# Re-ordering small pieces of VectorE and ScalarE work around the recurrence and the output projection of a hybrid RWKV-7 / mLSTM decoder trunk

## Chip, cores and metric

The kernel runs on one core of a Trainium2 chip. The metric is the device time of one execution in microseconds (us), inputs and outputs in device memory.

## What is computed

Two layers are applied to a prompt of 256 tokens and to 8 sample sequences of 8 tokens, 320 token columns in all, with the same weights. The reference's layer, cut to what matters:

```
def _layer(x, st, w):
    x = _layer_norm(ALPHA * x + 0.5 * _swiglu(x, wg1, wu1, wd1), ...)
    p = x @ w['w_in']                      # 1024 -> RWKV columns and mLSTM columns
    ya, shift, wkv = _rwkv7(p[..., :RWKV_COLS], ...)     # matrix-state recurrence, group norm, bonus, gate
    yb, conv, C, n, m = _mlstm(p[..., RWKV_COLS:], ...)  # conv + silu for q and k, chunked matrix memory
    mix = jnp.concatenate([ya, yb], axis=-1) @ w['w_out']
    x = _layer_norm(ALPHA * x + mix, ...)
    x = _layer_norm(ALPHA * x + 0.5 * _swiglu(x, wg2, wu2, wd2), ...)
```

In the RWKV half every chunk of 64 tokens gives `y = (y - mean) * rsqrt(var + eps)` over each head's 64 values, and then `(y * gn_g + gn_b + bonus) * g`.

## The kernel before, in words

Activations lie transposed: 1024 features are 8 tiles of 128 partitions by 320 columns. A weight is used in chunks of 128 x 1024 fp32 words (512 KB). SyncE loads a chunk into one of four slots of `raw`; ScalarE rounds it into `whi` (`split_hi`, L2101); VectorE writes the remainder into `wlo` (`split_lo`, L2217); TensorE makes three passes per 128 x 128 block (L1905 to L1907), so a chunk is 24 matmuls. `LOOK` is 3: the chunk for position p + 3 is split while position p is multiplied. `split_hi(q)` needs the slot's earlier user, position q - 4, to be finished (`used`), and the load of q + 4 into `raw` waits for `split_lo(q)`. Positions are numbered through the layer: `WI` is the first of the 30 chunks of `w_in`, `WO` the first of the 8 of `w_out`, `U2` (= `WO` + 8) the first of the second SwiGLU.

Each engine runs its own instruction stream, written out by hand; semaphores join them. Four places matter here.

*Input projection.* TensorE runs `in_tile(t)` for t = 0 to 29 and puts small products between them. One is `gate_columns`: 20 tiny matmuls into bank 4, which wait for `bonus_read`, that is, until VectorE's `bonus_terms` (L1275, in its iteration t == 20) has read banks 4 to 7. ScalarE's counterpart is `copy_gate_columns` (L975 to L980), with an Exp; from its iteration t = 23 on ScalarE computes Silu for the convolved q and k (`silu_of`, L922).

*Recurrence.* `recurrence` on TensorE, `vector_recurrence` and `scalar_recurrence` step through four chunks of 64 tokens. For chunk c VectorE copies u, updates the state (L1490, L1492) and pre-multiplies the decay (L1496). `head_spread(dve, slot(i))` (L1458 to L1468, six small dependent instructions with drains between) makes mean and variance of a finished chunk for the group norm; `slot(NPC)` is the samples' chunk. After the fourth chunk the square roots come from ScalarE (L1096), VectorE normalises (L1519, L1522), TensorE transposes the result back (`y_back`, L837) and the final state (L844), and VectorE forms `ya` (L1526 to L1533) and its remainder (`mix_lo`, L1451).

*Start of the output projection.* `first_mixes` runs the first three chunks of `w_out` together, 72 matmuls: first the four k-tiles of the mLSTM half, then the four of the RWKV half, each of which waits for `ya_split`. It starts once `lo_ready` shows that all three chunks are split.

*Rest of the output projection.* Five chunks follow. Per output tile p VectorE adds the residual (`residual`, L2224, the loop variable `mixed(p)`), ScalarE squares it (`squares`, L2106), and GpSimd adds z and its square of tiles 0 to 6 into running sums (`group_sums`, L2372). TensorE then sums both over partitions (L1969, L1976, L1978), and the layer norm follows. The next SwiGLU can start only behind it.

## Time and profile before

| what | value |
|---|---|
| device time, median of 3 runs | 1638.73 us (1636.58 to 1641.48) |
| the profiled execution: device time | 1636.58 us |
| the profiled execution: span from first to last instruction | 1634.5 us |
| mean granted TensorE clock | 0.965 of full |
| TensorE matmul busy | 1549.8 us, 95% |
| VectorE busy | 865.3 us, 53% |
| ScalarE busy | 665.4 us, 41% |
| GpSimd busy | 416.1 us, 25% |
| DMA moved | 197.75 MB, mean 121 GB/s |

Busy time is an average over stages with different limits. A matmul's shown duration overlaps its neighbours', so the distance between starts counts. An engine that shows idle time costs nothing unless another waits for it; the number in square brackets of a row is that idle time and what ended it.

### The profile page before, as it was taken

The page shows a single profiled execution, that of the slowest core. Times are in us where ns is not written, and L with a number is a line of the kernel's source. Part 1 is how long each engine was busy: PE and PEld are TensorE (multiplying, and loading weights), DVE is VectorE, ACT ScalarE, POOL GpSimd, SP SyncE. Part 2 cuts the span into 40 slices and gives each one's busy share as a digit, 9 for nine tenths or more (in the row PEclk, how much of TensorE's full clock was granted, in tenths as well). Part 3 has the DMA queues.
Part 4 walks back from the last instruction along what each step waited for, and adds up shares of the span by engine and source line. Part 5 has one row for each costly group of instructions (what it writes and reads, how often), then busy time and mean ns, then how long its engine had stood idle before and what let it go on. Part 6 is the DMA issues. An engine that isn't in the chain of part 4 may idle for free.

```text
span 1634.5 us, 34807 instructions
## 1 busy us (share of the span) xinstructions
PE 1549.8 (95%) x13868; PEld 1486.7 (91%) x13868; DVE 865.3 (53%) x1347; ACT 665.4 (41%) x1071; POOL 416.1 (25%) x427
## 2 busy tenths in 40 slices
PE   7999999999998899999899999999999998999994
PEld 7999998998977799999799999989978787999993
DVE  4444436686356764444464444366944577444334
ACT  4333235656432443333343333357563245333323
POOL 6222552013121432221052221020132324222011
PEclk9999999999997899999999999999999899999997
DMA  7455552442122555544354545434330443544420
GB/s 205 144 151 150 160 152 71 124 112 75 28 62 78 149 147 148 154 143 153 103 147 144 151 143 165 118 96 111 96 76 3 115 119 108 164 143 152 148 97 32
DMA packets 307200, 197.75 MB, mean 121 GB/s; under 512 B 7516, under 2 KB 282320, under 8 KB 307096
## 3 DMA queue, kind: packets, MB, share of 16 engines
q1 hardware_dynamic: 303512, 189.64, 39.9%
q0 software_dynamic: 3584, 6.62, 1.6%
q8 instruction: 77, 1.26, 0.3%
q14 instruction: 27, 0.22, 0.0%
HBM read 187.46 MB, written 8.78 MB: 120 GB/s over the span
## 4 chain that ended last, share of the span: by engine, by line
PE 89%; DVE 5%; ACT 3%; POOL 1%; DVEq 1%; issue 1%; DMA 0%; ACTq 0%; POOLq 0%
PE bank L1905 25%; PE bank L1907 24%; PE bank L1906 24%; PE bank L674 1%; PE bank L690 1%; PE bank L585 1%; PE bank L686 1%; PE bank L561 1%; PE bank L1976 1%; POOL xl L2349 1%; PE bank L423 1%; DVE x L2250 1%; PE bank L1978 1%; PE bank L433 1%; DVE z L2248 1%
## 5 line engine op out<-in xcount | busy, mean ns | idle before, releaser
L1905 PE MATMUL bank<-xh,whi 128*128 128x320 f32 x2016 | 632.8, 314 | 31.6 <-POOL xl L2379 24.7
L2217 DVE TENSOR_TENSOR wlo<-raw,whi 128x1024 fp32r<-128x1024 f32 x340 | 428.2, 1262 | 401.2 <-ACT whi L2101 400.5
L1906 PE MATMUL bank<-xl,whi 128*128 128x320 f32 x2016 | 628.5, 312 | 0.0
L1907 PE MATMUL bank<-xh,wlo 128*128 128x320 f32 x2016 | 628.2, 312 | 0.0
L2101 ACT ACTIVATE whi<-raw 128x1024 fp32r<-128x1024 f32 x340 | 359.2, 1060 | 573.9 <-PE bank L1907 569.4
L1905 PEld LDWEIGHTS bank<-xh,whi 128*128 128x128 f32 x2016 | 383.6, 190 | 38.4 <-issue 32.6
L1906 PEld LDWEIGHTS bank<-xl,whi 128*128 128x128 f32 x2016 | 383.8, 190 | 0.5
L1907 PEld LDWEIGHTS bank<-xh,wlo 128*128 128x128 f32 x2016 | 383.4, 190 | 0.0
L2359 POOL TENSOR_TENSOR hl<-scratch,hh 128x320 f32 x88 | 146.1, 1661 | 435.9 <-DVE scratch L2270 435.9
L1905 PE MATMUL bank<-hh,whi 128*128 (+1 forms) x704 | 218.4, 310 | 0.7 <-ACT vec L2137 0.7
L1907 PE MATMUL bank<-hh,wlo 128*128 (+1 forms) x704 | 217.2, 309 | 0.0
L1906 PE MATMUL bank<-hl,whi 128*128 (+1 forms) x704 | 217.2, 309 | 0.0
L1905 PEld LDWEIGHTS bank<-hh,whi 128*128 128x128 f32 x704 | 132.3, 188 | 1.3 <-ACT vec L2137 1.0
L1906 PEld LDWEIGHTS bank<-hl,whi 128*128 128x128 f32 x704 | 132.3, 188 | 0.3
L1907 PEld LDWEIGHTS bank<-hh,wlo 128*128 128x128 f32 x704 | 132.3, 188 | 0.0
L2269 DVE TENSOR_TENSOR hh<-scratch,bank 128x320 f32 (+1 forms) x88 | 42.9, 488 | 121.4 <-PE bank L1907 118.8
L2379 POOL TENSOR_TENSOR xl<-x,xh 128x320 fp32r<-128x320 f32 x48 | 46.8, 974 | 200.0 <-DVE x L2250 200.0
L1066 ACT ACTIVATE z<-bank 128x512 f32<-128x512 f32 (+1 forms) x54 | 27.8, 515 | 93.0 <-PE bank L690 92.4
L391 POOL TENSOR_TENSOR gbias<-ones 1x1 f32<-1x1 f32 x10 | 13.9, 1391 | 195.5 <-DVE scratch L1203 133.5
L2119 ACT ACTIVATE xh<-z,vec 128x320 fp32r<-128x320 f32 x48 | 31.4, 655 | 43.6 <-DVE z L2246 43.6
L2270 DVE TENSOR_TENSOR scratch<-scratch,bank 128x320 f32<-128x320 f32 x88 | 42.3, 481 | 0.0
L2106 ACT ACTIVATE scratch<-z 128x320 f32<-128x320 f32 x48 | 20.4, 470 | 53.2 <-DVE z L2224 53.2
(363 smaller groups left out, 1568.0 us busy)
## 6 DMA issues: line engine op xcount, KB each, us to landing
raw<-in_ffn_wg SPq DMA_DIRECT2D x88, 512.0 KB, 3.8
raw<-in_ffn_wu SPq DMA_DIRECT2D x88, 512.0 KB, 3.8
raw<-in_ffn_wd SPq DMA_DIRECT2D x88, 512.0 KB, 3.6
raw<-in_w_in SPq DMA_DIRECT2D x60, 512.0 KB, 3.8
raw<-in_w_out SPq DMA_DIRECT2D x16, 512.0 KB, 5.4
raw<-in_state_C SPq DMA_DIRECT2D x8, 512.0 KB, 6.5
out_s_C<-raw SPq DMA_DIRECT2D x8, 512.0 KB, 3.5
ring<-in_state_wkv POOLq DMA_DIRECT2D x2, 1024.0 KB, 8.5
```

What stands on the lines that cost most here:

```text
L1066: act.activation(xx[:, c, lo:hi, :, :].rearrange("p x j s -> p (x j s)"), bank[2 + n % 2][:, lo * NJ * CH:hi * NJ * CH], ACT.Copy).then_in ...
L1905: pe.matmul(out, w_hi, hi, start=start, stop=False)
L1906: pe.matmul(out, w_hi, lo, start=False, stop=False)
L1907: return pe.matmul(out, w_lo, hi, start=False, stop=stop)
L2101: act.activation(whi[:, slot, :], raw[:, slot, :], ACT.Copy).then_inc(hi_ready.sem, 1)
L2106: act.activation(sq[:, o, :], z[:, o, :], ACT.Square).then_inc(sq_ready.sem, 1)
L2119: act.activation(xh[:, o, :], z[:, o, :], ACT.Identity, scale=g, bias=b).then_inc(xh_ready.sem, 1)
L2217: dve.tensor_tensor(wlo[:, slot, :], raw[:, slot, :], whi[:, slot, :].bitcast(F32), ALU.subtract).then_inc(lo_ready.sem, 1)
L2269: dve.tensor_tensor(out, silu[:, s, :], bank[d % RS][:, 0:T], ALU.mult)
L2270: dve.tensor_tensor(hval[:, s, :], silu[:, s, :], bank[d % RS][:, 0:T], ALU.mult).then_inc(up_done.sem, 1)
L2359: pool.tensor_tensor(at(hl), hval[:, k % 2, :], at(hh).bitcast(F32), ALU.subtract).then_inc(hl_done.sem, 1)
L2379: pool.tensor_tensor(xl[:, o, :], x[:, o, :], xh[:, o, :].bitcast(F32), ALU.subtract).then_inc(x_ready.sem, 1)
```

## The change

Four orders are altered; no instruction is added or dropped by hand. In `vector_recurrence` the `head_spread` of slot 1 goes from ahead of the third state update to behind it, and that of the samples goes from ahead of the fourth state update to behind the chunk loop. The three `split_lo` of the first `w_out` chunks go ahead of the normalisation. `gate_columns` and `copy_gate_columns` go from t == 24 to t == 22. In the output projection both streams become a plain loop over the eight chunks: ScalarE `split_hi(p + 3)` then `squares(p)`, VectorE `split_lo(p + 3)` then `residual(p)`; before, the first three residuals and squares stood together, and from the fourth on each residual stood ahead of its split on VectorE.

```diff
--- before.py
+++ after.py
@@ -1479,11 +1479,6 @@
                 if c == 2:
                     dve.wait_ge(samples_mm.sem, samples_mm.by(L, 3))
                     dve.tensor_copy(uv[PART[0], NPC, :, 0, :], heads4(bank[3])[PART[0]]).then_inc(us_ready.sem, 1)
-                    dve.wait_ge(y_ready.sem, y_ready.by(L, 2))
-                    head_spread(dve, slot(1))
-                if c == 3:
-                    dve.wait_ge(ys_ready.sem, ys_ready.by(L, 1))
-                    head_spread(dve, slot(NPC))
                 dve.wait_ge(s_mm.sem, s_mm.by(L, c + 1))
                 if c == 0:
                     dve.wait_ge(ends_left.sem, ends_left.by(L, 32))
@@ -1506,13 +1501,19 @@
                     dve.wait_ge(samples_mm.sem, samples_mm.by(L, 2))
                     tt(rsb_s[:, :, :], heads4(bank[3]), yr[:, slot(NPC), :, :], ALU.add).then_inc(rs_ready.sem, 1)
                 if c == 2:
+                    dve.wait_ge(y_ready.sem, y_ready.by(L, 2))
+                    head_spread(dve, slot(1))
                     dve.wait_ge(yb_hi.sem, yb_hi.by(L, 1))
                     tt(xl[:, NJ:KT, :], og[:, :, :], xh[:, NJ:KT, :].bitcast(F32), ALU.subtract).then_inc(
                         yb_split.sem, 1)
+            dve.wait_ge(ys_ready.sem, ys_ready.by(L, 1))
+            head_spread(dve, slot(NPC))
             dve.wait_ge(y_ready.sem, y_ready.by(L, 3))
             head_spread(dve, slot(2)).then_inc(gvar_ready.sem, 1)
             dve.wait_ge(y_ready.sem, y_ready.by(L, NPC))
             head_spread(dve, slot(3)).then_inc(gvar_ready.sem, 1)
+            for n in range(LOOK):
+                split_lo(WO + n)
             for part, (first, n) in enumerate(((0, NPC), (NPC, 1))):
                 dve.wait_ge(gsd_ready.sem, gsd_ready.by(L, part + 1))
                 sd = gnst[:, 1, first * NJ:(first + n) * NJ]
@@ -1520,8 +1521,6 @@
                 dve.drain()
                 ys = yr[:, first:first + n, :, :].rearrange("p c j v -> p (c j) v")
                 tt(ys, ys, bcast(sd.rearrange("p (n o) -> p n o", o=1), 2, NA), ALU.mult).then_inc(yn_ready.sem, 1)
-            for n in range(LOOK):
-                split_lo(WO + n)
             dve.wait_ge(y_back.sem, y_back.by(L, 1))
             stt(out=ya[:, 0, :], in0=bank[0][:, 0:T], scalar=col(V_GG, 0), in1=bonus[:, 0, :], op0=ALU.mult,
                 op1=ALU.add)
@@ -2061,7 +2060,7 @@
                         key_norms(pe, L)
                     if t == 15:
                         bonus_sums(pe, L)
-                    if t == 24:
+                    if t == 22:
                         gate_columns(pe, L)
                     in_tile(t)
                 tensor_mixers(pe, L)
@@ -2182,17 +2181,13 @@
                         logarithms(act, L)
                     if t == 17:
                         second_exponents(act, L)
-                    if t == 24:
+                    if t == 22:
                         copy_gate_columns(act, L)
                 scalar_mixers(act, L, split_hi)
 
-                split_hi(WO + LOOK)
-                split_hi(WO + LOOK + 1)
-                squares(0, LOOK, 1)
-                split_hi(WO + LOOK + 2)
-                for p in range(LOOK, KT):
-                    split_hi(WO + p + LOOK)
-                    squares(p, p + 1, 1)
+                for p in range(WO, WO + KT):
+                    split_hi(p + LOOK)
+                    squares(p - WO, p - WO + 1, 1)
                 layer_norm(1)
                 ffn(U2, 1, 2, range(NPOS, NPOS + LOOK) if L + 1 < DEPTH else [])
             for n, (_, rows) in enumerate(TT):
@@ -2323,17 +2318,9 @@
                         conv(dve, L, t - 20)
                 vector_mixers(dve, L, split_lo)
 
-                def mixed(p):
-                    residual(p, p + 1, 1, 1.0 / ALPHA, WO_BANKS[p % 4], lambda o: WO + o + 1)
-
-                split_lo(WO + LOOK)
-                for p in range(LOOK):
-                    mixed(p)
-                split_lo(WO + LOOK + 1)
-                split_lo(WO + LOOK + 2)
-                for p in range(LOOK, KT):
-                    mixed(p)
-                    split_lo(WO + p + LOOK)
+                for p in range(WO, WO + KT):
+                    split_lo(p + LOOK)
+                    residual(p - WO, p - WO + 1, 1, 1.0 / ALPHA, WO_BANKS[(p - WO) % 4], lambda o: WO + o + 1)
                 layer_norm(1)
                 ffn(U2, 1, 2, range(NPOS, NPOS + LOOK) if L + 1 < DEPTH else [])
             for n, (_, rows) in enumerate(TT):
```

## Rows read from the trace of the kernel before

**Rows 1.** The page's chain that ended last, by engine, share of the span.

```profile
PE 89%; DVE 5%; ACT 3%; POOL 1%; DVEq 1%; issue 1%; DMA 0%; ACTq 0%; POOLq 0%
```

**Rows 2.** Timeline, layer one, input projection: start us, duration us, engine, instruction.

```profile
357.62 0.31 PE L1905 MATMUL bank<-xh,whi 128*128 128x320 f32 x1
...
360.37 1.68 DVE L1275 TENSOR_TENSOR scratch<-bank,scratch 128x320 f32<-128x320 f32 x4
...
364.75 0.49 PE L423 MATMUL bank<-ident,scratch 32*128 32x32 f32 x3
```

**Rows 3.** Timeline, layer two, the same place.

```profile
1159.89 1.68 DVE L1275 TENSOR_TENSOR scratch<-bank,scratch 128x320 f32<-128x320 f32 x4
...
1164.65 0.49 PE L423 MATMUL bank<-ident,scratch 32*128 32x32 f32 x3
```

**Rows 4.** Timeline of ScalarE, layer one, around copy_gate_columns.

```profile
372.95 1.28 ACT L980 ACT_TABLE_LOAD   x1
...
375.62 1.28 ACT L922 ACT_TABLE_LOAD   x1
```

**Rows 5.** Timeline of VectorE, layer one, end of the recurrence.

```profile
509.31 0.42 DVE L1492 TENSOR_TENSOR scratch<-scratch,bank 128x256 f32<-128x256 f32 x1 [1.01 <-PE bank L816]
...
512.93 1.49 DVE L1510 TENSOR_TENSOR xl<-scratch,xh 128x1280 fp32r<-128x1280 f32 x1 [2.69 <-ACT xh L1090]
...
518.24 0.42 DVE L1492 TENSOR_TENSOR scratch<-scratch,bank 128x256 f32<-128x256 f32 x1
...
520.89 0.41 DVE L1458 TENSOR_REDUCE scratch<-scratch 128x4 f32<-128x256 f32 x1
...
523.19 0.24 DVE L1519 RECIPROCAL scratch<-scratch 128x16 f32<-128x16 f32 x1
...
525.24 3.49 DVE L2217 TENSOR_TENSOR wlo<-raw,whi 128x1024 fp32r<-128x1024 f32 x3
```

**Rows 6.** Timeline of TensorE, the same stretch.

```profile
517.51 0.69 PE L816 MATMUL bank<-scratch 128*64 128x64 f32 x16
...
524.88 2.55 PE L837 MATMUL bank<-ident,scratch 64*64 64x64 f32 x80 [1.44 <-DVE scratch L1522]
...
528.88 0.39 PE L1905 MATMUL bank<-xh,whi 128*128 128x320 f32 x1 [0.98 <-DVE wlo L2217]
```

**Rows 7.** Timeline, layer one, output projection: VectorE, ScalarE and GpSimd.

```profile
538.83 1.37 DVE L2224 SCALAR_TENSOR_TENSOR z<-bank,x 128x320 f32<-128x320 f32 x3 [2.20 <-PE bank L1907]
...
539.85 0.88 POOL L2372 TENSOR_TENSOR scratch<-z 128x320 f32<-128x320 f32 x1 [7.70 <-DVE z L2224]
...
540.12 1.69 DVE L2217 TENSOR_TENSOR wlo<-raw,whi 128x1024 fp32r<-128x1024 f32 x1
...
546.34 0.88 POOL L2372 TENSOR_TENSOR scratch<-scratch,z 128x320 f32<-128x320 f32 x1 [0.15 <-issue]
...
547.16 1.22 DVE L2217 TENSOR_TENSOR wlo<-raw,whi 128x1024 fp32r<-128x1024 f32 x1
547.28 0.47 ACT L2106 ACTIVATE scratch<-z 128x320 f32<-128x320 f32 x1 [1.78 <-DVE z L2224]
...
547.65 1.05 ACT L2101 ACTIVATE whi<-raw 128x1024 fp32r<-128x1024 f32 x1
...
557.31 0.49 DVE L2224 SCALAR_TENSOR_TENSOR z<-bank,x 128x320 f32<-128x320 f32 x1 [1.90 <-PE bank L1907]
```

**Rows 8.** Timeline of TensorE: first matmul behind layer one's second norm.

```profile
566.75 0.61 PE L1905 MATMUL bank<-xh,whi 128*128 128x320 f32 x1 [7.10 <-POOL xl L2379]
```

**Rows 9.** Windows: busy us (x instructions) per engine, granted clock, DMA share, GB/s.

```profile
366.90:370.80 3.90, 3.90 (x17) 3.90 (x17) 3.60 (x7) 1.98 (x6) 0.00 (x0) 0.56 0.60 156
566.80:572.10 5.30, 5.30 (x20) 5.30 (x21) 4.97 (x10) 1.50 (x3) 2.45 (x3) 0.50 0.00 0
815.20:817.90 2.70, 2.70 (x10) 2.70 (x11) 2.54 (x6) 0.66 (x1) 0.98 (x1) 0.50 0.02 6
1167.00:1171.00 4.00, 4.00 (x29) 4.00 (x29) 3.70 (x7) 1.98 (x6) 0.00 (x0) 1.00 0.55 152
```

## The prediction, made before the changed kernel was timed

> **What bounds the kernel now.** I read the page's chain that ended last first: 89% of it is TensorE [rows 1], so only what makes TensorE wait, or slows it, can cost or gain. Then I went to the places the diff touches, in the timelines of all engines, once in layer one and once in layer two, 799.3 us later. They look alike to 0.1 us, so each term counts twice. In the input projection the reader is to see when VectorE finishes `bonus_terms` and where TensorE is at that time [rows 2, 3]. At the end of the recurrence, that VectorE has no pause from 518.24 on and TensorE waits for it twice, 1.44 and 0.98 us [rows 5, 6]. In the output projection, that TensorE's chunks are ready well ahead and VectorE and ScalarE wait for TensorE [rows 7]. Last, which clock TensorE gets after a pause [rows 8, 9]. Three edits each put something late in front of TensorE, as follows.
>
> **The move to t == 22.** `gate_columns` starts at 364.75 in layer one [rows 2]. It would now stand two chunks earlier, 48 matmuls of which the first starts at 357.62 (7.13 us, so 3.5 us per chunk). It waits for `bonus_read`, given by the last of four VectorE instructions that run from 360.37 for 1.68 us: 362.05. VectorE is in its own backlog there, in iteration 20 while TensorE is at 22, and nothing in the diff makes it earlier. TensorE stands still for 362.05 - 357.62 = 4.4 us. Behind it in its queue are chunks 22 to 29 and all of the mixers. In layer two 1164.65 - 7.13 = 1157.52, and 1159.89 + 1.68 = 1161.57: 4.05 us [rows 3]. Sum **+8.5 us**. Nothing makes it up later: every chunk and every following product comes behind in the same queue. Below nothing it can't go by these rows, as long as TensorE reaches t = 22 at the same time as now.
>
> The same move takes Exp out from between Silus. ScalarE loads a table of 1.28 us for the Exp [rows 4] and one more for the next Silu; at t == 22 the last function was an Exp and neither is needed, 2.6 us per layer. I cost it at nothing: no wait of TensorE in this stretch is for ScalarE, and it stays covered as long as ScalarE's Silu results are ahead of TensorE, which now comes 4.4 us later. The Trainium skill, ScalarE: Activation LUTs, section What ACT_TABLE_LOAD costs, puts a switch at 2.66 us, with a drain behind the load. By that estimate ScalarE would save 5.3 us per layer, and this is the rule that speaks for the change. It would only alter the rival below in which ScalarE paces.
>
> **End of the recurrence.** The third state update starts at 509.31 after 1.01 us of waiting for TensorE, so the `head_spread` ahead of it delayed nothing [rows 5]. Behind the update, at about 510.2, it takes 2.3 us (520.89 to 523.19 is one) and ends at 512.5, inside the pause that now ends at 512.93: no cost, no gain. The samples' `head_spread` is different. The fourth update starts at 518.24, when TensorE's product ends (517.51 + 0.69 = 518.20 [rows 6]), so that `head_spread` is entirely under a wait now. Moved behind the loop it stands in the unbroken VectorE chain: +2.3 us, and its old place becomes idle. Then the three splits (3.49 us) go ahead of the normalisation. VectorE after the change: last `head_spread` ends at 523.19 + 2.30 = 525.49; splits to 528.98; TensorE may transpose 1.69 us later (524.88 - 523.19), at 530.67; its 96 small matmuls took 524.88 to 528.88 - 0.98 = 527.90, 3.02 us, so the first mix starts at 533.69 instead of 528.88 [rows 5, 6]. That is +4.8 us. The splits are then long ready, so the old wait of 0.98 us is gone, already in the sum. Late next would be `ya`, whose first piece VectorE starts right behind the transposes; but TensorE first has 36 matmuls of the mLSTM half, 5.3 us at 3.5 us per 24, and before the change `ya` began only at 528.73, at the same distance to TensorE. No cost. Queued loads are untouched: the splits that free `raw` end at 528.98 instead of 528.73. Sum over both layers **+9.6 us**. Bounds: 2 x 2.5 if only the wait for the transposes moved with the samples' `head_spread`, 2 x 5.8 if both steps add without the 0.98.
>
> **The loop of the output projection.** Now the streams read ScalarE: hi(p+3), square(p); VectorE: lo(p+3), residual(p). square(p) needs residual(p), residual(p) stands behind lo(p+3), lo(p+3) needs hi(p+3), and hi(p+3) stands behind square(p-1). That is one ring, and both engines go round it in turn, one engine idle while the other works. A round is residual 0.49, ScalarE's square until the next may start 0.37 (547.28 to 547.65), hi 1.05, lo 1.22: 3.13 us [rows 7], less than a chunk's 3.5. But there are seven rounds from residual 0 to residual 7, and they start only when chunk 0 is done, which is at the end of `first_mixes`, with chunks 0, 1 and 2 together; TensorE has only five chunks left then. Before, the last residual started 557.31 - 538.83 = 18.5 us after the first. GpSimd lengthens the round: behind each residual from the second on it adds z and its square, 0.88 + 0.15 + 0.88 us [rows 7]. A split that started at 540.12, while GpSimd's add of 539.85 ran until 540.73, ended at 541.81, 1.08 us behind that add. So in a round the adds run until 0.49 + 1.91 = 2.40, and the split ends at 3.48. Seven rounds: 3.13 + 6 x 3.48 = 24.0 us, +5.5 us per layer, **+11.0 us**. Between 7 x 3.13 = 21.9 (+3.4) without any hindrance and 7 x 3.60 = 25.2 (+6.7) with the longest split of these rows, 1.69, each time. Chunks 4 to 7 still get their splits in time: lo(4) ends about 2.5 us into chunk 3. The running sums and the two last squares follow residual 7 as they do now, the norm follows them, and the second SwiGLU follows the norm; nothing hides it. In the old order residual 4 didn't wait for hi(8), and the ring was open.
>
> The Trainium skill, SBUF — State Buffer, section Who interferes with whom, says that a VectorE instruction with two SBUF inputs and a reading GpSimd one exclude each other for a whole instruction. By that the round would be the 3.48 us and not the 3.13 of the engines alone, 24.0 against 21.9 us; the trace agrees with the exclusion in the one split above.
>
> **The clock.** After a pause of 7.10 us TensorE restarts at half of its 2.4 GHz [rows 8]: 5.3 us at 0.50 there and 2.7 us at 0.50 after another norm [rows 9]. Half of the mean of 4.0 is 2.0 us lost. The new pause ahead of the transposes is 530.67 - 523.45 = 7.2 us: 2.0 in each layer. The new pause of 4 us at t == 22 probably does the same; in layer one the tiny matmuls alone already brought 0.56 for 3.9 us, 1.7 us lost, in layer two nothing (1.00) [rows 9], so it adds 0.3 and 2.0. Behind the norm the pause exists already. Sum **+6.3 us**, between 0 (pauses too short) and 8.9 (5.3 us at half each time).
>
> **The sum.** 8.5 + 9.6 + 11.0 + 6.3 = 35.4 us. Against the profiled execution's own time, 1636.6 us, that is **1672 us**. This execution was the fastest of the three shown; against their median of 1638.7 the same sum gives 1674. Own range of this case: 1636.6 + 8.5 + 9.6 + 6.8 = 1661 to 1636.6 + 8.5 + 9.6 + 13.4 + 8.9 = 1677.
>
> **Rivals.**
> - *The ring doesn't bind*, because ScalarE's and VectorE's steps overlap more than I read, and the last residual stays with the last chunk. For it: a round of 3.13 is less than a chunk. Against: seven rounds against five chunks. 1672 - 11 = 1661. 9%.
> - *TensorE does not wait at t == 22*, so that this edit does nothing: VectorE would have to finish `bonus_terms` 4 us earlier. Its row speaks against it. Without the wait and its clock: 1672 - 8.5 - 2.3 = 1661. 6%.
> - *The recurrence's tail is covered*, because something else than VectorE's chain decides when the mixes start: 1672 - 9.6 - 4 = 1658. Against it the 1.44 us wait on L1522. 6%.
> - *Faster: the weight loads pace the kernel.* Then the TensorE delays vanish in waits for loads, and splits that stand ahead of residuals free `raw` earlier, by the residual and its wait (0.49 + 1.90 = 2.4 us [rows 7]) per layer: 1636.6 - 4.8 = 1632. It decides from the point at which a chunk lands after its split could start. Against it: DMA's share of the chain is 0% [rows 1]. 2%. A ScalarE-paced input projection, with 2 x 2.6 us of table loads saved, would give about the same and is in this chance.
> - *Worse*: the ring is slower by other waits, or the clock stays at half through the first mixes: over 1682. 3%. All hidden, no change: 2%.
>
> **Numbers.** Forecast 72%. The range 1657 to 1682 takes in the three single-edit rivals. 0.3% (4.9 us) is about what this measurement can tell from no change: slower 96%, same 2%, faster 2%.
>
> **What the profile after would show.** TensorE idle about 4 us ahead of the gate's matmuls, on VectorE L1275, in both layers; two fewer table loads per layer; VectorE idle some 2.3 us ahead of the fourth update; TensorE idle about 7 us on L1522 and no wait for a split behind it; residuals 3.1 to 3.6 us apart, alternating with ScalarE, the last one some 5 us behind the last chunk; granted clock 0.50 behind the new pauses. The prediction is wrong if the residuals follow the chunks at 3.5 us from the end of `first_mixes`, or if TensorE reaches t = 22 later than VectorE's L1275.

## The result, and the profile after

| | before | after |
|---|---|---|
| median of the timed runs | 1640.11 us (1636.58 to 1644.14, 4 runs) | 1678.61 us (1678.28 to 1679.74, 4 runs) |
| profiled execution, its span | 1636.58, 1634.5 us | 1676.48, 1674.7 us |
| mean granted clock of TensorE | 0.965 | 0.955 |
| ScalarE instructions | 1071 | 1067 |

The ratio after to before is 1.0236, with a 95% interval from 1.0218 to 1.0254: the change makes the kernel 38.5 us slower. The profiled executions are 39.9 us apart; the prediction's sum was 35.4. The forecast of 1672 us stood on the profiled execution of the kernel before, which at 1636.58 us is 3.5 us below the median of the timed runs. So 1678.61 lies 6.6 us over the forecast, and a little over the prediction's own range, which ended at 1677; the wider range of 1657 to 1682 holds it.

First the page of the kernel after: busy time by engine, then the chain that ended last, which answers to [rows 1].

```profile
PE 1562.3 (93%) x13868; PEld 1497.5 (89%) x13868; DVE 866.8 (52%) x1347; ACT 659.8 (39%) x1067; POOL 406.0 (24%) x427
...
PE 83%; DVE 7%; ACT 4%; issue 2%; POOL 1%; DVEq 1%; POOLq 1%; ACTq 0%; DMA 0%
```

TensorE still bounds the kernel, but it lost six points of the chain, and the loss names VectorE, ScalarE, issue and GpSimd's sequencer (POOLq). Which waits these are stands in TensorE's own waits in the kernel after: us in total, how often, the longest.

```profile
PE bank L1904 <- POOL xl L2366: 25.6, 6, 7.2
...
PE bank L837 <- DVE scratch L1523: 14.3, 2, 7.2
PE bank L1968 <- POOL scratch L2359: 8.6, 2, 4.3
PE bank L423 <- DVE scratch L1275: 8.3, 2, 4.3
```

The first is the old pause behind the norms, there before too. The other three come twice, once per layer: ahead of the gate's matmuls (4.3 us), ahead of the transposes (7.2, to which both the spreads and the splits add), and ahead of the sums of the norm (4.3). The last of these is not in the prediction.

**Move of the gate columns.** Timeline of the kernel after, both layers. It answers to [rows 2 to 4].

```profile
360.30 1.68 DVE L1275 TENSOR_TENSOR scratch<-bank,scratch 128x320 f32<-128x320 f32 x4
362.03 3.87 PE L423 MATMUL bank<-ident,scratch 32*128 32x32 f32 x20 [4.33 <-DVE scratch L1275]
...
373.79 1.28 ACT L922 ACT_TABLE_LOAD   x1
...
1178.87 1.68 DVE L1275 TENSOR_TENSOR scratch<-bank,scratch 128x320 f32<-128x320 f32 x4
...
1180.60 3.87 PE L423 MATMUL bank<-ident,scratch 32*128 32x32 f32 x20 [3.92 <-DVE scratch L1275]
```

VectorE's instructions start where they did in layer one (360.30 against 360.37), and TensorE now waits for them. The load at 373.79 is the only table load left in this stretch; before, there were the two of [rows 4] and an earlier one.

**End of the recurrence.** VectorE and TensorE in layer one of the kernel after, answering to [rows 5, 6].

```profile
524.19 0.42 DVE L1487 TENSOR_TENSOR scratch<-scratch,bank 128x256 f32<-128x256 f32 x1 [2.29 <-PE bank L816]
...
526.84 0.41 DVE L1458 TENSOR_REDUCE scratch<-scratch 128x4 f32<-128x256 f32 x1
...
529.14 0.41 DVE L1458 TENSOR_REDUCE scratch<-scratch 128x4 f32<-128x256 f32 x1
...
531.45 3.49 DVE L2212 TENSOR_TENSOR wlo<-raw,whi 128x1024 fp32r<-128x1024 f32 x3
...
535.18 1.23 DVE L1523 TENSOR_TENSOR scratch<-scratch 128x1024 f32<-128x1024 f32 x1
...
536.55 4.53 PE L837 MATMUL bank<-ident,scratch 64*64 64x64 f32 x80 [7.15 <-DVE scratch L1523]
...
541.65 0.42 PE L1904 MATMUL bank<-xh,whi 128*128 128x320 f32 x1
```

VectorE idles 2.29 us ahead of the fourth update, where the samples' `head_spread` used to be. After it come the spreads, one more than before, then the three splits, and only then the normalisation that TensorE waits for. The first mix, at 541.65, has no wait for a split any more.

**Loop of the output projection.** One round of the ring in layer one of the kernel after, with the norm's sums behind it, answering to [rows 7, 8].

```profile
568.45 0.48 DVE L2219 SCALAR_TENSOR_TENSOR z<-bank,x 128x320 f32<-128x320 f32 x1
568.96 0.47 ACT L2105 ACTIVATE scratch<-z 128x320 f32<-128x320 f32 x1 [2.04 <-DVE z L2219]
569.00 0.89 POOL L2359 TENSOR_TENSOR scratch<-scratch,z 128x320 f32<-128x320 f32 x1 [1.56 <-DVE z L2219]
569.34 1.04 ACT L2100 ACTIVATE whi<-raw 128x1024 fp32r<-128x1024 f32 x1
570.03 0.86 POOL L2359 TENSOR_TENSOR scratch<-scratch 128x320 f32<-128x320 f32 x1
570.41 1.57 DVE L2212 TENSOR_TENSOR wlo<-raw,whi 128x1024 fp32r<-128x1024 f32 x1 [1.48 <-ACT whi L2100]
571.90 0.48 DVE L2219 SCALAR_TENSOR_TENSOR z<-bank,x 128x320 f32<-128x320 f32 x1
...
574.37 2.50 PE L1968 MATMUL bank<-scratch,ones 128*128 128x320 f32 x4 [4.30 <-POOL scratch L2359]
575.32 0.48 DVE L2219 SCALAR_TENSOR_TENSOR z<-bank,x 128x320 f32<-128x320 f32 x1
...
579.04 0.49 DVE L2225 TENSOR_SCALAR scratch<-bank 128x320 f32<-128x320 f32 x1 [3.25 <-PE bank L1977]
```

Follow one round: residual 568.45, square 568.96, rounding 569.34, split 570.41, residual 571.90. Each starts as soon as what it needs or stands behind is over, ScalarE idles 2.04 us while VectorE works, VectorE 1.48 us while ScalarE works, and none of these rows waits for a chunk of TensorE. The split overlaps GpSimd's second add and takes 1.57 us instead of 1.22. So the round is 3.45 us, against the 3.48 of the prediction. The prediction used here the Trainium skill, SBUF — State Buffer, section Who interferes with whom: a VectorE instruction with two SBUF inputs and a reading GpSimd one exclude each other for a whole instruction. The trace agrees: the split ends 1.09 us behind the add, nearly its whole 1.22 us.

Windows of the kernel after, with the columns of [rows 9]: the gate, the transposes, the norm's sums and the restart behind the norm.

```profile
362.10:370.70 8.60, 8.60 (x38) 8.56 (x39) 6.34 (x10) 0.00 (x0) 0.00 (x0) 0.50 0.47 124
536.60:541.30 4.70, 4.70 (x89) 4.70 (x91) 0.57 (x2) 0.00 (x0) 0.00 (x0) 0.50 0.69 202
574.40:578.80 4.40, 4.40 (x8) 2.50 (x8) 1.40 (x2) 1.95 (x3) 0.00 (x0) 0.50 0.57 168
586.20:589.10 2.90, 2.90 (x11) 2.90 (x12) 2.75 (x6) 0.66 (x1) 1.11 (x2) 0.50 0.00 0
```

In all four TensorE works at 0.50, which is 1.2 of its 2.4 GHz.

The ledger: how much later the same instruction starts in the kernel after, and what each stretch adds.

| | layer one | adds | layer two | adds |
|---|---|---|---|---|
| `bonus_terms` (L1275) | -0.07 | | 18.98 | |
| first scores (L705), behind the input projection | 6.65 | 6.7 | 27.15 | 8.2 |
| fourth state update | 5.95 | -0.7 | 27.61 | 0.5 |
| transposes (L837) | 11.67 | 5.7 | 33.32 | 5.7 |
| first mix in layer one; first residual in layer two | 12.77 | 1.1 | 33.67 | 0.4 |
| last residual | 18.01 | 5.2 | 38.86 | 5.2 |
| first VectorE instruction of the norm | 19.36 | 1.35 | 39.69 | 0.8 |
| span's end | | | 40.2 | 0.5 |

The gate costs 14.9 us by this table, up to the first scores (predicted 8.5 and 2.3 of clock), the recurrence's end 12.9 (9.6 and 4.0), the ring 10.4 and the sums behind it 2.2 (11.0).

### The profile page after: what moved, and what is told of

The parts are those of the page before. It is cut to its first block, busy times and chain, and to the rows that moved or that the text cites. A ratio compares the mean times of both kernels' runs of the same rounds, so it can differ in the third digit from the quotient of the medians.

```text
span 1674.7 us, 34803 instructions
## 1 busy us (share of the span) xinstructions
PE 1562.3 (93%) x13868; PEld 1497.5 (89%) x13868; DVE 866.8 (52%) x1347; ACT 659.8 (39%) x1067; POOL 406.0 (24%) x427
## 4 chain that ended last, share of the span: by engine, by line
PE 83%; DVE 7%; ACT 4%; issue 2%; POOL 1%; DVEq 1%; POOLq 1%; ACTq 0%; DMA 0%
PE bank L1904 23%; PE bank L1905 22%; PE bank L1906 22%; DVE wlo L2212 1%; PE bank L674 1%; POOLq L2357 1%; PE bank L690 1%; PE bank L585 1%; PE bank L423 1%; PE bank L686 1%; PE bank L1975 1%; PE bank L561 1%; POOL xl L2336 1%; PE bank L1977 1%; PE bank L1968 1%
## 5 line engine op out<-in xcount | busy, mean ns | idle before, releaser
L391 POOL TENSOR_TENSOR gbias<-ones 1x1 f32<-1x1 f32 x10 | 13.6, 1363 | 210.2 <-DVE scratch L1203 133.5
```

## The experiments

Each is timed against the kernel before on the same chip, in five rounds. The medians of the kernel before in the three sets were 1642.22, 1642.08 and 1641.76 us.

**gate_only.** Only the move, in TensorE's and in ScalarE's loop.

```diff
-                    if t == 24:
+                    if t == 22:
                         gate_columns(pe, L)
...
-                    if t == 24:
+                    if t == 22:
                         copy_gate_columns(act, L)
```

> The kernel before with only gate_columns and copy_gate_columns moved to t == 22. Theory (TensorE waits for bonus_terms 4.3 and 3.9 us, and the pause drops its clock to half for about 10 us in each layer, as in the trace of the changed kernel: the scores start 6.7 and 8.2 us later): 15 us slower (13 to 16), TensorE idle 8.3 us on L1275. Rival one (only the waits, the rest of the 15 us comes from elsewhere in the changed kernel): 8 to 11 us slower. Rival two (ScalarE's saved table loads give something back): under 8 us.

Measured 1653.61 us (1651.73 to 1658.56), ratio 1.0071 [1.0054, 1.0089], +11.4 us. First a row of this kernel's timeline, layer one, then the window behind the wait:

```profile
362.00 3.87 PE L423 MATMUL bank<-ident,scratch 32*128 32x32 f32 x20 [4.33 <-DVE scratch L1275]
```

```profile
362.10:370.50 8.40, 8.40 (x37) 8.37 (x38) 6.32 (x10) 0.00 (x0) 0.00 (x0) 0.50 0.47 123
```

The wait and the half clock behind it come with this edit alone. The time is below the 13 to 16 us that were expected, and nearer to the first rival's 8 to 11; how much is wait and how much clock is taken up with gate_fill7 below. The two saved table loads per layer buy nothing that can be seen.

**spreads_only.** Only the two `head_spread`s are moved.

```diff
                 if c == 2:
...
-                    head_spread(dve, slot(1))
-                if c == 3:
-                    dve.wait_ge(ys_ready.sem, ys_ready.by(L, 1))
-                    head_spread(dve, slot(NPC))
...
+                    dve.wait_ge(y_ready.sem, y_ready.by(L, 2))
+                    head_spread(dve, slot(1))
                     dve.wait_ge(yb_hi.sem, yb_hi.by(L, 1))
...
+            dve.wait_ge(ys_ready.sem, ys_ready.by(L, 1))
+            head_spread(dve, slot(NPC))
             dve.wait_ge(y_ready.sem, y_ready.by(L, 3))
```

> The kernel before with only the two head_spreads moved. Theory (the samples' head_spread leaves a wait and stands in the unbroken VectorE chain): TensorE's transposes start 2.3 us later per layer, 4.6 us in all, and up to 2 us more per layer if the pause of 3.75 us ahead of them halves the clock: 5 to 9 us slower. Rival (the state updates come earlier and this pays, or slot 1's move is what costs): no change or faster, fourth update earlier than before relative to the third.

Measured 1646.94 us (1643.11 to 1650.82), ratio 1.0028 [1.0016, 1.0039], +4.7 us. In its timeline the wait ahead of the transposes grows from 1.44 to 3.75, by the 2.3 us of one spread, and behind this longer pause the transposes take 4.10 us instead of 2.55:

```profile
528.79 4.10 PE L837 MATMUL bank<-ident,scratch 64*64 64x64 f32 x80 [3.75 <-DVE scratch L1521]
```

The old wait of 0.98 us for a split takes up most of that slowing: from the transposes to the first residual this kernel needs 0.5 us more in layer one and 0.4 in layer two. So its trace gives 5.6 us in all, within the interval of what was timed (2.6 to 6.4). From the third state update to the fourth it takes 8.71 us (511.12 to 519.83) against 8.93 before, so the spread of slot 1 in its new place holds up nothing.

**splits_only.** Only the three splits go ahead of the normalisation.

```diff
+            for n in range(LOOK):
+                split_lo(WO + n)
             for part, (first, n) in enumerate(((0, NPC), (NPC, 1))):
...
-            for n in range(LOOK):
-                split_lo(WO + n)
             dve.wait_ge(y_back.sem, y_back.by(L, 1))
```

> The kernel before with only the three splits of the first w_out chunks ahead of the normalisation. Theory: 3.4 us later normalisation, less the 0.98 us for which TensorE waited for a split, 2.5 us per layer, 5 us in all, up to 2 us more per layer by the clock after a pause of 4.9 us: 5 to 9 us slower. Rival (the first mixes need the splits as much as the normalised values, so the order is indifferent): within 2 us.

Measured 1651.69 us (1650.23 to 1652.12), ratio 1.0053 [1.0039, 1.0068], +9.5 us. The wait is 3.4 us longer, the length of the three splits, the old wait of 0.98 us is gone, and the transposes take 4.53 us instead of 2.55:

```profile
529.60 4.53 PE L837 MATMUL bank<-ident,scratch 64*64 64x64 f32 x80 [4.84 <-DVE scratch L1524]
```

**loop_only.** Only the loops of the output projection, as in the diff above.

> The kernel before with only the plain loops of the output projection. Theory (ring of ScalarE and VectorE, seven rounds of 3.1 to 3.5 us): last residual 5.2 us later, norm 6.0 to 6.6 us later because the sums on TensorE then run at half clock; 12 us slower (10 to 14), TensorE idle about 4.3 us per layer on L2359. Rival (a round is shorter than a chunk, so the ring is hidden and what I saw in the changed kernel is the late start of the first mixes): within 3 us.

Measured 1654.88 us (1650.96 to 1657.81), ratio 1.0069 [1.0050, 1.0087], +12.7 us. The timeline has the same wait ahead of the norm's sums, so this wait belongs to the loop:

```profile
562.52 2.50 PE L1969 MATMUL bank<-scratch,ones 128*128 128x320 f32 x4 [4.30 <-POOL scratch L2360]
```

The four parts together are 11.4 + 4.7 + 9.5 + 12.7 = 38.3 us, against 38.5 for the whole change. Each of the four carries an uncertainty of 2 to 3 us, so the agreement to 0.2 is partly luck; but none of them hides another by more than a few us.

**loop_open.** As loop_only, but VectorE keeps one split in hand: the split that a residual stands behind is no longer the one that needs ScalarE's newest rounding.

```diff
+                split_lo(WO + LOOK)
                 for p in range(WO, WO + KT):
-                    split_lo(p + LOOK)
                     residual(p - WO, p - WO + 1, 1, 1.0 / ALPHA, WO_BANKS[(p - WO) % 4], lambda o: WO + o + 1)
+                    if p > WO:
+                        split_lo(p + LOOK)
```

> The kernel with only the loops changed, ScalarE's loop as in the change, but VectorE issues residual(p) ahead of split_lo(p + 3) from p = 1 on (split_lo(3) stays first). Nothing else differs from the plain loops that cost 12.7 us. Theory (the ring is closed only because residual(p + 1) stands behind lo(p + 4), which needs the square of p): with this swap lo(p + 3) needs the square of p - 1 and the ring is open, residuals follow the chunks, within 2 us of the kernel before. Rival (ScalarE's loop, where hi stands behind the squares, or GpSimd's sums are what is late): 6 us or more of the 12.7 stay.

Measured 1641.09 us (1638.67 to 1644.41), ratio 0.9992 [0.9981, 1.0003]. The same instructions, the same loop on ScalarE, and the 12.7 us are gone. In its timeline the last residuals follow TensorE's chunks again, 3.52 us apart:

```profile
552.92 0.49 DVE L2220 SCALAR_TENSOR_TENSOR z<-bank,x 128x320 f32<-128x320 f32 x1 [1.74 <-PE bank L1907]
...
556.44 0.49 DVE L2220 SCALAR_TENSOR_TENSOR z<-bank,x 128x320 f32<-128x320 f32 x1 [1.40 <-PE bank L1907]
...
559.96 0.49 DVE L2220 SCALAR_TENSOR_TENSOR z<-bank,x 128x320 f32<-128x320 f32 x1 [1.90 <-PE bank L1907]
```

This is the cleanest proof of the set: what costs is the closed ring, and not the new order on ScalarE.

**gate_busy and gate_fill7.** How much of the gate is wait, and how much is clock? As gate_only, but TensorE runs extra matmuls in the pause. Nobody reads their results, and the kernel's outputs stay as they were. gate_fill7 has 7 instead of 10.

```diff
                     if t == 22:
+                        pe.wait_ge(out_ready.sem, out_ready.by(L, t - RS - NRW + 1))
+                        for _ in range(10):
+                            pe.matmul(bank[t % RS][:, 0:T], ident[:, :], keep64[:, :], start=True, stop=True)
                         gate_columns(pe, L)
```

> The move to t == 22 alone, which cost 11.4 us, with ten extra fp32 matmuls of constants (0.43 us each, result unused) on TensorE ahead of the gate's wait, in the pause of 4.3 and 3.9 us. Output unchanged. Theory (11.4 us are 8.3 of waiting and the rest the clock): the wait is filled, the clock stays at full through the pause as before the change, TensorE is at chunk 22 no later: 8 to 9 us slower than before, gate's 20 matmuls 2.2 us instead of 3.9. Rival (the clock is no part, or falls by the tiny matmuls anyway): 11 us or more slower.

Measured 1647.23 us (1644.49 to 1654.58), ratio 1.0032 [1.0019, 1.0046], +5.2 us. Timeline of gate_busy:

```profile
358.92 5.54 PE L2067 MATMUL bank<-keep,ident 128*128 128x320 f32 x20
...
364.39 2.16 PE L423 MATMUL bank<-ident,scratch 32*128 32x32 f32 x20
```

The fillers (two records each, so x20 for ten) took 0.55 us apiece, more than I had allowed, and held up the gate's matmuls 1.0 us in layer one and 1.4 in layer two beyond the end of the old pause. Still the kernel is 6 us faster than with the pause empty, and faster than the 8 to 9 us slower that were expected. The gate's 20 matmuls take 2.16 us, not 3.87. The run with seven fillers removes the overrun:

> As gate_busy, with seven extra matmuls instead of ten: the profile showed 0.55 us for each where I had taken 0.43, so ten overran the pause by 1.2 us per layer; seven are 3.85 us and fit. Theory (of the 11.4 us of the move 8.3 are the wait and the rest the clock): stretch from bonus_terms to the scores 4 us longer than before instead of 7, gate's matmuls 2.2 us, 6 to 9 us slower than the kernel before. Rival (no clock share): 11 us slower.

Measured 1644.26 us (1642.44 to 1649.18), ratio 1.0022 [1.0010, 1.0035], +2.5 us by the medians, 3.6 by the ratio. Timeline of gate_fill7, layers one and two:

```profile
358.84 3.93 PE L2067 MATMUL bank<-keep,ident 128*128 128x320 f32 x14
...
363.32 2.16 PE L423 MATMUL bank<-ident,scratch 32*128 32x32 f32 x20 [0.55 <-DVE scratch L1275]
...
1166.74 2.16 PE L423 MATMUL bank<-ident,scratch 32*128 32x32 f32 x20 [0.16 <-DVE scratch L1275]
```

Window of gate_fill7, layer one, the same 8.6 us behind the start of the gate's matmuls for which the kernel after had 0.50:

```profile
363.40:372.00 8.60, 8.60 (x65) 8.56 (x66) 7.91 (x14) 3.01 (x13) 0.00 (x0) 1.00 0.48 129
```

TensorE is held up just as long as in gate_only, since the fillers stand where the pause stood, and yet it is 8 to 9 us faster by the medians. By this contrast the clock is a large part of the edit's price: some 8 us of 11.4 as timed, each with an uncertainty of 2 to 3 us, and 6.8 of 15.1 in the traces. There, from `bonus_terms` to the first scores, layers one and two take 29.3 and 28.2 us before, 36.0 and 36.6 in gate_only, 32.2 and 33.7 in gate_fill7. Both kernels came out faster than was expected of them (13 to 16 and 6 to 9 us slower): by these stretches gate_only should be 15 us over before and gate_fill7 8, and 11.4 and about 3 were timed.

Part of this gap is the one profiled execution of the kernel before. At 1636.58 us it lies 3.5 to 5.6 us below all four of that kernel's medians. The stretch from the first scores to the fourth state update, both layers together, takes 258.0 us in it, 262.9 in the profiled execution of loop_open (1641.86 us), 258.3 in gate_only and 256.3 in gate_fill7. Before and loop_open have the same instructions and the same waits there; in layer one the granted clock is 0.91 in the first and 0.88 in the second. Measured from loop_open's execution, gate_only's (1653.03) is 11.2 us longer and gate_fill7's (1644.26) 2.4, which is near what was timed. So a single profile prices an edit to some 5 us and no better. Whether the hold of 8.25 us also gives something back in the recurrence stays open.

**splits_busy.** As splits_only, with eleven such matmuls in the pause ahead of the transposes.

```diff
             pe.wait_ge(y_ready.sem, y_ready.by(L, NPC))
+            pe.wait_ge(s_ready.sem, s_ready.by(L, NPC))
+            for _ in range(11):
+                pe.matmul(bank[0][:, 0:T], ident[:, :], keep64[:, :], start=True, stop=True)
```

> The splits ahead of the normalisation alone, which cost 9.5 us, with eleven extra fp32 matmuls of constants (0.43 us each, result unused) on TensorE in the pause of 4.8 us ahead of the transposes. Output unchanged. Theory (2 x 2.5 us are order, the rest is TensorE's clock after the pause): transposes at 0.22 us each instead of 0.31, 5 to 6 us slower than before. Rival (the order itself costs more than my sum, the clock nothing): 9 us slower still.

Measured 1650.72 us (1650.19 to 1654.50), ratio 1.0053 [1.0038, 1.0069]: the same as splits_only. Its timeline:

```profile
523.32 6.19 PE L834 MATMUL bank<-keep,ident 128*128 128x320 f32 x22
...
529.43 2.55 PE L840 MATMUL bank<-ident,scratch 64*64 64x64 f32 x80
```

The transposes are back at 2.55 us, which is 2.0 us less, but they start 1.2 us later, because the fillers overran the pause. From the fourth state update to the norm this kernel needs 45.0 us in layer one, splits_only 46.3, and before 41.4. So the trace gives back 1.3 us per layer, and in the timed runs (8.6 against 9.5 us slower) this can't be told from noise. The 5 to 6 us that were expected are missed. The clock is in the profile; on time the run is inconclusive.

**norm_busy and norm_fill12.** The kernel before, with fillers in the pauses that it always had: 15 (12) ahead of each restart behind a norm, except the one ahead of the input projection, and 38 (32) ahead of the last transposes.

```diff
+                    if base != WI:
+                        for _ in range(12):
+                            pe.matmul(bank[3][:, 0:T], ident[:, :], keep64[:, :], start=True, stop=True)
...
+            for _ in range(32):
+                pe.matmul(bank[3][:, 0:T], ident[:, :], keep64[:, :], start=True, stop=True)
```

> The kernel before with extra fp32 matmuls of constants (0.43 us each, result unused) in pauses that it has already: 15 of them ahead of the second SwiGLU in both layers and ahead of layer two's first, 38 ahead of the final transposes. Output unchanged. Theory (after a pause of 7.1 us the first 3 to 5 us run at half clock, 2 us lost each, and 2.7 us in the final transposes): 7 to 10 us faster than before. Rival (the lower clock is the load's own and not the pause's): no change or slower.

Measured 1638.02 us (1634.33 to 1641.06), ratio 0.9972 [0.9961, 0.9984], -4.1 us, against 7 to 10 expected. The fillers took 8.24 us for a pause of 7.1, so twelve are enough:

> As norm_busy, with twelve extra matmuls per norm (6.6 us, pause 7.1) and 32 at the end (17.6 us, pause 18.1). Theory: the 1.1 us by which fifteen overran three pauses and the 2.8 us of the last come back: 8 to 10 us faster than the kernel before. Rival (the overrun was hidden behind the norm's slower stream of results): 4 us faster as before.

Measured 1634.68 us (1631.18 to 1639.15), ratio 0.9965 [0.9952, 0.9978]: faster than both kernels, by 5.7 us against the kernel before by the ratio and 7.1 by the medians. The 8 to 10 that were expected are missed again. The row of this kernel's waits of TensorE behind the norms:

```profile
PE bank L1905 <- POOL xl L2384: 8.4, 14, 1.7
```

Windows of the fillers and of the restart in layer one:

```profile
560.00:566.80 6.80, 6.33 (x24) 4.16 (x22) 5.54 (x10) 3.57 (x6) 0.94 (x1) 1.00 0.27 77
566.80:569.50 2.70, 2.17 (x13) 1.93 (x14) 2.54 (x5) 0.66 (x2) 1.02 (x2) 1.00 0.00 0
```

And two rows of the timeline there:

```profile
566.98 0.39 PE L1905 MATMUL bank<-xh,whi 128*128 128x320 f32 x1 [0.65 <-POOL xl L2384]
568.89 0.41 PE L1905 MATMUL bank<-xh,whi 128*128 128x320 f32 x1 [0.35 <-POOL xl L2384]
```

The final transposes, in the kernel before and in norm_fill12:

```profile
1625.11 5.37 PE L2084 MATMUL bank<-ident,x 128*128 128x128 f32 x24 [18.09 <-POOL xl L2379]
```

```profile
1625.31 2.84 PE L2089 MATMUL bank<-ident,x 128*128 128x128 f32 x24 [0.89 <-POOL xl L2384]
```

The clock behind the norm is 1.00 instead of the 0.50 of [rows 9]. The gain there is far less than the half clock seemed to cost, since at full clock TensorE now waits for GpSimd's next tile of `xl`: 12 waits of 0.35 to 0.70 us, 5.6 us in all, behind the three filled pauses (the other two of the row stand ahead of input projections, whose pauses were not filled). Before, that stream was hidden behind the slow matmuls. From the norm's first VectorE instruction to TensorE's 72nd weight matmul behind it the kernel before needs 20.01, 19.61 and 19.75 us, norm_fill12 19.55, 19.59 and 19.55. That is 0.7 us for all three pauses. In norm_busy it is 19.54, 19.62 and 19.54: the overrun there cost nothing either, as the rival in norm_fill12's expectation had it.

At the end it is different, since nothing else paces the final transposes: from the last norm to the end of the kernel it is 27.46 us before, 27.53 in norm_busy, whose fillers overran, and 25.42 in norm_fill12. So the filled stretches account for 2.7 us of the 5.7. The rest stands in no stretch that these traces compare, and the kernel before's profiled execution lies below that kernel's medians; no run fills only the norms or only the end. Restart losses are not simply half of the time at 0.50.

**later_yb.** An attempt at the recurrence's end: the wait of VectorE for ScalarE in [rows 5] (2.69 us) is to go, by moving the remainder it waits for, and ScalarE's work beside it, from c == 2 to c == 3.

```diff
+                if c == 3:
+                    act.wait_ge(left_done.sem, left_done.by(L, NLEFT))
+                    act.activation(xh[:, NJ:KT, :], og[:, :, :], ACT.Copy).then_inc(yb_hi.sem, 1)
+                    for n in range(LOOK):
+                        split_hi(WO + n)
...
-                if c == 2:
+                if c == 3:
                     dve.wait_ge(yb_hi.sem, yb_hi.by(L, 1))
```

> The kernel before with the mLSTM half's rounding (yb), its remainder and ScalarE's three splits moved from the third to the fourth step of the recurrence, so that VectorE no longer waits 2.7 us for ScalarE ahead of the fourth step. Theory (the tail of the recurrence is VectorE's unbroken chain, and a pause taken out ahead of it makes all of it earlier): transposes 1 to 2 us earlier per layer, 2 to 4 us faster in all. Rival (the work only moves into the chain and takes the pause's place): no change.

Measured 1642.08 us (1639.35 to 1644.64), ratio 1.0002 [0.9990, 1.0013]: nothing. Its timeline shows why:

```profile
525.67 4.10 PE L837 MATMUL bank<-ident,scratch 64*64 64x64 f32 x80 [2.84 <-DVE scratch L1523]
```

TensorE waits 2.84 us here and not 1.44: the remainder moved out of a wait and into the chain behind the fourth update. VectorE then stood 1.81 and 2.13 us for TensorE in the place where it had stood for ScalarE. The fourth update did come 0.9 us sooner behind the third (8.01 us against 8.93), but the chain behind it grew by 1.4, and after the longer pause the transposes took 4.10 us instead of 2.55. It is the mistake of the change under study, made again: the 2.69 us had looked like a cost and were for the most part a cover.

**best.** norm_fill12 and later_yb together.

> norm_fill12 and later_yb together. Both theories: they touch different stretches and add, 10 to 13 us faster than the kernel before. If only one of them holds, its own figure.

Measured 1638.53 us (1632.72 to 1642.37), ratio 0.9977 [0.9964, 0.9990]. That is 3.8 us faster than the kernel before, not the 10 to 13 that were expected, and not better than norm_fill12 alone, which has the lowest median of all.

## Why the prediction was right, and where its sizes were off

**That TensorE bounds, and each edit puts something late in front of it: shown.** Each edit alone made its own part slower, and within their uncertainty the parts add up to the whole.

**The wait at t == 22: as worked out.** 4.33 and 3.92 us against 4.4 and 4.05. The rival without this wait falls with the same rows.

**The table loads cost and save nothing: held.** Four ScalarE instructions fewer, and gate_only is 11.4 us slower nonetheless. The rows behind the two loads of [rows 4] in the kernel before:

```profile
374.24 0.18 ACT L980 ACTIVATE scratch<-bank 128x8 f32<-128x8 f32 x1
...
376.92 0.42 ACT L922 ACTIVATE scratch<-z 128x256 f32<-128x256 f32 x1
```

The next instruction starts 0.01 and 0.02 us behind the load's end, so a switch costs ScalarE 1.3 us here, and its busy time fell by 5.6 us for four loads. The prediction had quoted the Trainium skill, ScalarE: Activation LUTs, section What ACT_TABLE_LOAD costs, with 2.66 us for a switch, of which a drain is the larger part. The load agrees with the trace, 1.28 us; the drain is not to be seen there, and the measurement decides. On the kernel's time neither figure shows, as ScalarE's work lies beside TensorE's.

**Slot 1 costs nothing, the samples' spread 2.3 us: held.** The wait ahead of the transposes grew by 2.3 us, and the fourth update came no later behind the third. The 4.7 us that spreads_only was timed at happen to be 2 x 2.35, but its trace has 5.6, with 0.5 and 0.4 of slower transposes in them. The rival of a covered tail falls.

**The splits ahead of the normalisation: held.** The forecast for both edits was transposes 5.8 us later and the first mix 4.8, with 2.0 of clock 6.8. Measured from the fourth update in layer one they are 5.7 (11.67 - 5.95) and 6.8 us later (12.77 - 5.95).

**The ring: held.** Rounds of 3.12 for the first, 3.30 for the second and 3.42 to 3.48 later, against 3.13 and 3.48; the last residual 5.2 us later per layer, against 5.5. loop_open shows that it is the ring and nothing else.

**Mis-sized: the clock at the gate.** The prediction gave it 0.3 + 2.0 us, from the pauses behind norms. But behind a norm full-size matmuls follow; here a pause is followed by 20 tiny ones, and the trace has 0.50 over the whole of 362.1 to 370.7, where [rows 9] had 0.56 over 3.9 us. That it lasts because of the tiny ones is argued from these rows; no run puts other work behind this pause. Between `bonus_terms` and the scores the ledger has 6.7 + 8.2 = 14.9 us. Less the waits of 8.25, this leaves 6.6 us for the clock where 2.3 were forecast, and the fillers show that this part is real. That is the largest error: +4.3 us. The gap in gate_fill7 keeps its exact size open.

**Missed: the norm's sums.** "The running sums and the two last squares follow residual 7 as they do now" is the sentence that failed. TensorE's first sums (L1968) now come behind a pause of 4.30 us on GpSimd's running sum, and so they run at half clock, 2.50 us for four matmuls. In the kernel before they take 1.34:

```profile
557.22 1.34 PE L1969 MATMUL bank<-scratch,ones 128*128 128x320 f32 x4
```

The norm starts 1.35 and 0.8 us later than the last residual alone would make it: 2.2 us. The ring made the last residual late and made TensorE idle ahead of it. The second effect was derivable from the first and from [rows 8, 9], and I had counted clock losses only at pauses that I had drawn myself.

**Clock at the transposes: about as forecast.** From their start to the first mix they take 5.10 us (536.55 to 541.65) against 3.02, so 2.1 in layer one, against 2.0. In layer two only 0.4 is added up to the first residual, not 1.1, since there the clock rose while they still ran: 0.68 over 1357.5 to 1362.2, where layer one had 0.50.

```profile
1357.47 3.92 PE L837 MATMUL bank<-ident,scratch 64*64 64x64 f32 x80 [7.15 <-DVE scratch L1523]
```


**The sum.** By the ledger: 35.4, plus 4.1 at the gate (14.9 - 10.8) and 2.2 for the norm's sums, less 0.6 of the ring (10.4 - 11.0) and 0.7 of the recurrence's end (12.9 - 13.6), is 40.4. The spans are 40.2 us apart. The sum was 5 us low against these profiles and 3 against the medians, and both misses that weigh, at the gate and at the norm's sums, are clock behind a new pause.

## What to carry to other kernels

Before you move work on an engine, look at what its old place lies under: work under a wait is free, and the same work at the place where its neighbours wait for it costs its full length. Check a loop over two engines for a ring, step by step; if "mine stands behind what needs yours, and yours behind what needs mine" closes, one item of lookahead on one side opens it again; here it did so at no cost. And count a new pause of TensorE twice, with its length and with the half clock behind it, wherever the pause comes from; but count the half clock only as far as nothing else paces what comes behind the pause. Compare medians before you trust a difference of a few us between two profiles.

## What the runs showed of the hardware

- After pauses of 3.9 to 7.2 us TensorE worked at 0.50 for 2.7 to 8.6 us. The longest is the gate's, where the work behind the pause begins with 20 matmuls of up to 32 columns. After pauses of 2.84 us (later_yb) and 3.75 us (spreads_only) the transposes took 4.10 us instead of 2.55, at a mean of 0.62 over 4.5 us.
- Matmuls whose results nobody reads, run in the pauses behind norms and ahead of the final transposes, kept the clock at 1.00 behind the first of these norms and made the kernel 5.7 us faster (ratio 0.9965). Behind the norms that gave 0.7 us of it, at the end 2.0. Each took 0.55 us for 128x128 by 320 columns in plain f32, against 0.15 us from one start to the next in the kernel's own fp32r stream (7.13 us for 48).
- A filler that overran its pause cost its overrun ahead of the transposes (1.2 us later, splits_busy) and nothing behind a norm (norm_busy), where GpSimd's tiles set the pace.
- At half clock TensorE hid GpSimd's stream of `xl`; at full clock it waited for it, 5.6 us over 12 waits in this execution.
- The same instructions with the same waits took 258.0 us in one execution and 262.9 in another, with granted clocks of 0.91 and 0.88 in layer one of that stretch.
- A table load on ScalarE took 1.28 us, and the next instruction started 0.01 to 0.02 us behind it.
